# Who issues the transposing transfers of a state-space branch: sync and GpSimd in halves, or sync alone

### Which function is being tuned?

```python
def _layer(x, attn_fn, h0_re, h0_im, p):
    z = _rmsnorm(x, p['norm1_g']) @ p['w_in']
    q, k, v, u, g = jnp.split(z, [o1, o2, o3, o4], axis=-1)
...
    attn, k_state, v_state = attn_fn(q, k, v, p['attn_sinks'])
    ssm, h_re, h_im = _s5_branch(u, h0_re, h0_im, p)
    g_attn, g_ssm = jnp.split(gates, 2, axis=-1)
    mixed = g_attn * (attn @ p['w_attn_o']) + g_ssm * (ssm @ p['w_ssm_o'])
    x = x + mixed @ p['w_out']
    hdn = jax.nn.relu(_rmsnorm(x, p['norm2_g']) @ p['w_up'])
    x = x + (hdn * hdn) @ p['w_down']

def _s5_branch(u, h0_re, h0_im, p):      # u: 512 channels = 32 groups of 16
...
    _, _, h_re, h_im = lax.associative_scan(_combine, (a_re, a_im, x_re, x_im), axis=0)
...
    y = jax.nn.gelu(y).astype(u.dtype)
    y = y * jax.nn.sigmoid(y @ p['w_glu'] + p['b_glu'])
```

### Which lines change?

GpSimd no longer issues any of the turning transfers; the sync engine issues all 16 (in the last block 32) of each turn one after the other. The semaphores and their counts stay as they were, and so do the order of TensorE's work and the data moved.

```diff
@@ sp_program: turn_u
-                for i in range(2):
+                for i in range(4):
                     for d in range(4):
                         sp.dma_start(out=UP[32 * d:32 * d + 32, i::4, 0:128],
-                                     in_=u_home(b)[32 * i:32 * i + 32, :, 128 * d:128 * d + 128]).then_inc(up_in, 16)
+                                     in_=u_home(b)[32 * i:32 * i + 32, :, 128 * d:128 * d + 128]).then_inc(up_in if i < 2 else up_in2, 16)
...
@@ sp_program: the branch's output, after w.wait_ge(yg_done, ...)
-                    for i in range(2):
+                    for i in range(4):
                         for d in range(4):
                             sp.dma_start(out=UY[32 * i:32 * i + 32, :, 128 * d:128 * d + 128],
-                                         in_=UP[32 * d:32 * d + 32, i::4, 0:128]).then_inc(yg_in, 16)
+                                         in_=UP[32 * d:32 * d + 32, i::4, 0:128]).then_inc(yg_in if i < 2 else yg_in2, 16)
...
@@ pool_program
-            def turn_u(b):
...
@@ pool_program: block
                 load_to(l, b, "so1")
-
-                w.wait_ge(yg_done, n.up("yg", 5 if b == 3 else 4))
-                if b > 0:
-                    w.wait_ge(mm_done, NUM[l, b - 1, "so", 7, 0])
-                for i in range(2, 4):
-                    for d in range(4):
-                        pool.dma_start(out=UY[32 * i:32 * i + 32, :, 128 * d:128 * d + 128],
-                                       in_=UP[32 * d:32 * d + 32, i::4, 0:128]).then_inc(yg_in2, 16)
...
                 load_to(l, b, "gs3")
                 if b < 3:
-                    turn_u(b + 1)
                     load_to(l, b + 1, "kv")
                     load_to(l, b + 1, "q0")
...
@@ pool_program, per layer
                 phases(l)
-                turn_u(0)
```

More of the change, by code:

```diff
@@ L500, in turn_u @@
                     w.wait_ge(yg_in2, n.at("yg_in"))
-                for i in range(2):
+                for i in range(4):
                     for d in range(4):
                         sp.dma_start(out=UP[32 * d:32 * d + 32, i::4, 0:128],
-                                     in_=u_home(b)[32 * i:32 * i + 32, :, 128 * d:128 * d + 128]).then_inc(up_in, 16)
+                                     in_=u_home(b)[32 * i:32 * i + 32, :, 128 * d:128 * d + 128]).then_inc(up_in if i < 2 else up_in2, 16)
                         if b == 3:
                             sp.dma_start(out=UP[32 * d:32 * d + 32, i::4, 128:144],
-                                         in_=u_home(b)[32 * i:32 * i + 32, :, 512 + 16 * d:528 + 16 * d]).then_inc(up_in, 16)
+                                         in_=u_home(b)[32 * i:32 * i + 32, :, 512 + 16 * d:528 + 16 * d]).then_inc(up_in if i < 2 else up_in2, 16)
             for l in range(L):
@@ L541, in sp_program @@
                         w.wait_ge(mm_done, NUM[l, b - 1, "so", 7, 0])
-                    for i in range(2):
+                    for i in range(4):
                         for d in range(4):
                             sp.dma_start(out=UY[32 * i:32 * i + 32, :, 128 * d:128 * d + 128],
-                                         in_=UP[32 * d:32 * d + 32, i::4, 0:128]).then_inc(yg_in, 16)
+                                         in_=UP[32 * d:32 * d + 32, i::4, 0:128]).then_inc(yg_in if i < 2 else yg_in2, 16)
                             if b == 3:
                                 sp.dma_start(out=UY[32 * i:32 * i + 32, :, 512 + 16 * d:528 + 16 * d],
-                                             in_=UP[32 * d:32 * d + 32, i::4, 128:144]).then_inc(yg_in, 16)
+                                             in_=UP[32 * d:32 * d + 32, i::4, 128:144]).then_inc(yg_in if i < 2 else yg_in2, 16)
                     n.up("yg_in", 256 if b == 3 else 128)
@@ L1753, in load_to @@
                 load(PLACE["a", l, b, name] + 1)
-            def turn_u(b):
-                w.wait_ge(u_out, n.up("u", 4 * len(subs_of(b))))
-                if b > 0:
-                    w.wait_ge(yg_in, n.at("yg_in"))
-                    w.wait_ge(yg_in2, n.at("yg_in"))
-                for i in range(2, 4):
-                    for d in range(4):
[L1763 to L1767, removed]
             def phases(l):
```

### What did one profiled run look like?

How to read it: one execution, slowest core, us unless ns; L and a number is a source line. 1 busy time by engine, 2 the same in 40 slices (tenths; PEclk the granted TensorE clock), 3 DMA queues, 4 the chain that set the end, 5 groups by cost and what they waited for, 6 DMA issues and landing times.

```text
span 2331.5 us, 33925 instructions; the slowest of 8 cores (2304.8 to 2331.5 us)
## 1 busy us (share of the span) xinstructions
PE 1868.5 (80%) x10878; PEld 1025.2 (44%) x10878; DVE 1215.3 (52%) x2249; ACT 695.9 (30%) x1185; POOL 695.4 (30%) x959
## 2 busy tenths in 40 slices
PE   0357788888667999999943588887877589999998
PEld 0143343445433555555522434343555245555554
DVE  2957575755433444444476667574663244444444
ACT  1234444443222111111132336352522411111111
POOL 2601313140311333333353031313104113333332
PEclk9769899998878999999966599999988789999999
DMA  8425733342240255452111043334324202222224
GB/s 209 135 54 107 183 107 111 109 115 85 70 99 1 38 85 87 83 82 46 37 55 55 1 118 109 109 109 110 99 82 96 54 12 42 39 37 37 37 37 149
DMA packets 82890, 188.19 MB, mean 81 GB/s; under 512 B 32544, under 2 KB 35360, under 8 KB 82528
## 3 DMA queue, kind: packets, MB, share of 16 engines
q0 software_dynamic: 43568, 143.85, 27.3%
q1 hardware_dynamic: 39152, 42.18, 5.7%
HBM read 214.96 MB, written 36.73 MB: 108 GB/s over the span
## 4 chain that ended last, share of the span: by engine, by line
PE 62%; DVE 17%; ACT 6%; issue 6%; DMA 3%; SPq 3%; POOLq 1%; POOL 1%; DVEq 0%; ACTq 0%
PE PS L597 56%; DVE a_R L1244 4%; SPq L544 2%; DVE XN L1247 1%; DMA a_UY<-a_UP 1%; DVE b_XN L1247 1%; POOLq L462 1%; DMA ident<-c_ident 1%; ACT SQ L973 1%; PE PS L607 1%; PE PS L702 1%; DVE a_Ma L1244 1%; PE PS L629 1%; DVE t_BX L1244 1%; DVE a_Xc L1431 1%
## 5 line engine op out<-in xcount | busy, mean ns | idle before, releaser
L1244 DVE TENSOR_TENSOR X<-X,PS 128x512 f32<-128x512 f32 (+2 forms) x720 | 426.2, 594 | 535.3 <-PE PS L597 526.2
L597 PE MATMUL PS<-XN,wr 128*128 128x512 bf16 (+2 forms) x2512 | 526.8, 366 | 147.8 <-DVE a_KT L1247 68.3
L597 PE MATMUL PS<-b_H,wr 128*128 128x512 bf16 (+1 forms) x2560 | 483.2, 348 | 20.2 <-DVE X L1244 19.9
L1858 POOL TENSOR_TENSOR b_H<-b_R 128x512 bf16<-128x512 bf16 (+1 forms) x320 | 284.4, 889 | 660.6 <-ACT b_R L1198 660.5
L597 PEld LDWEIGHTS PS<-XN,wr 128*128 128x128 bf16 x2512 | 252.0, 102 | 383.7 <-issue 181.8
L1198 ACT ACTIVATE b_R<-PS 128x512 bf16<-128x512 f32 (+1 forms) x320 | 167.2, 523 | 787.3 <-PE PS L597 779.4
L597 PE MATMUL PS<-b_XN,wr 128*128 128x288 bf16 (+1 forms) x2048 | 359.8, 334 | 14.4 <-DVE b_XN L1247 14.4
L597 PEld LDWEIGHTS PS<-b_H,wr 128*128 128x128 bf16 x2560 | 249.4, 99 | 240.5 <-issue 39.6
L597 PEld LDWEIGHTS PS<-b_XN,wr 128*128 128x128 bf16 x2048 | 201.0, 98 | 166.2 <-issue 19.0
L1750 POOL DMA_DIRECT2D wr<-wab x154 | 82.4, 537 | 544.9 <-PE PS L597 465.3
L597 PE MATMUL PS<-a_GA,wr 128*128 128x512 bf16 (+2 forms) x640 | 133.9, 363 | 4.0 <-POOL a_GA L1838 4.0
(11 more groups left out here) (181 smaller groups left out, 1906.2 us busy)
## 6 DMA issues: line engine op xcount, KB each, us to landing
wr<-wab POOLq DMA_DIRECT2D x154, 512.0 KB, 4.2
wr<-wf POOLq DMA_DIRECT2D x64, 512.0 KB, 6.7
wr<-wa POOLq DMA_DIRECT2D x22, 512.0 KB, 10.2
wab<-wr SPq DMA_DIRECT2D x22, 512.0 KB, 9.4
wab<-wa POOLq DMA_DIRECT2D x22, 512.0 KB, 5.3
yt<-X SPq DMA_DIRECT2D x3, 2048.0 KB, 8.1
X<-xt SPq DMA_DIRECT2D x2, 2048.0 KB, 19.9
X<-xt SPq DMA_DIRECT2D x1, 2304.0 KB, 30.3
```

Source lines behind the costliest of these rows:

```text
L597: mm = pe.matmul(out, lhsT=lh, rhs=rh, start=(i == 0), stop=(i == m))
L1244: return dve.tensor_tensor(out=out, in0=a, in1=b, op=o)
L1858: pool.tensor_tensor(out=B["H%d" % (x % 2)][:, j, 0:wd], in0=R[:, 0:wd], in1=R[:, 0:wd], op=ALU.mult).then_inc(hf_done, 1)
```

### How fast was the old version?

| what | value |
|---|---|
| time, median of 3 runs | 2458.53 us |
| the three runs | 2461.18, 2458.53, 2330.49 us |
| the profiled execution | 2332.82 us |
| its span on the slowest core | 2331.5 us |
| TensorE matmul busy | 1868.5 us, 80% |
| VectorE busy | 1215.3 us, 52% |
| ScalarE busy | 695.9 us, 30% |
| GpSimd busy | 695.4 us, 30% |
| DMA queue of GpSimd (q0) | 43568 packets, 143.85 MB, 27.3% of 16 engines |
| DMA queue of sync (q1) | 39152 packets, 42.18 MB, 5.7% of 16 engines |
| chain that ended last | PE 62%, DVE 17%, ACT 6%, issue 6%, DMA 3%, SPq 3%, POOLq 1% |

### What was predicted before the run?

TensorE's waits for both turns were taken to bound the kernel, paying later landings in full: +36 and about +20 us, together +56 to +65 us, giving 2518 us on the median, 2392 us on the lowest, range 2375 to 2555 us.

### What happened to the run time?

The kernel now needs 3.0% more time.

The changed kernel takes 1.030 times as long as before (95% interval 1.027 to 1.034), some 70 us more. Its three undisturbed times are 2396.8, 2399.5 and 2402.7 us, those of before 2327.9 and 2330.5 us; both kernels also have executions that are 1.5 to 11% longer than their fastest, with a lower clock on one die, and these are left out of the comparison but not out of the median over four runs, 2463.16 us.

What follows compares the result with a forecast made beforehand.

Steps and rivals of the forecast that it cites:

- The mechanism: Ahead of the gating and next block's state-space matmuls: TensorE waits; at the first already in all eight blocks, 41.3 us.
- The sum: Both turns over all blocks: branch output +36 us, u about +20 us, together +56 to +65 us.
- The term for the clock: TensorE's matmuls behind longer waits: sixteen gating matmuls took 4.97 us, not 3.61; about 1 us each once more.
- the gain in the first block: Branch output, block 0 of layer 0: lands at about 238 against 238.9 us (-1), GpSimd's delay behind weight loads gone.
- The strongest way to the other side: GpSimd's half landed late in most blocks, behind weight loads: turns end 2 to 3 us later, about +30 us, 2489 median.
- What GpSimd saved: GpSimd's saved issuing: worth little, since none of TensorE's listed waits names a weight load; no size given.

### Why was the prediction right, and the step that failed?

**The main cause, stated outright.** The turning transfers are small and TensorE waits for the last of each set, so a turn lasts as long as its issuing plus one landing. A sync issue takes 0.63 us here, for 32 KB, 16 KB and 4 KB alike. Two engines issued eight each at the same time; now one issues sixteen (thirty-two in the last block). Averaged over the eight cores of the profiled executions, TensorE's wait for the turned branch output went from 39.6 to 80.0 us and its wait for the turned u from 9.1 to 28.5 us: 59.8 us of the 75.1 us by which the mean span grew (2315.8 to 2390.9 us). Most of the rest, 12.6 us, is TensorE's own busy time, 1859.8 to 1872.4 us for the same matmuls at a lower granted clock.

**The mechanism was right.** The prediction said that at both places TensorE waits or nearly waits already, so that added issuing time is paid in full. Each half of the change alone shows it: with only the branch output's turn on sync alone the kernel took 2364.8 us against 2329.2 us, with only the turn of u 2353.8 us. With the whole change and the branch output's transfers cut in two besides, same bytes and twice the issues, it took 2491.7 us, 92 us more than the whole change, and the wait for the branch output was 95 us longer. With all the turning on GpSimd instead it took 2370.5 us: one issuer in place of two costs 41 us even there, and sync's slower issuing (0.63 against 0.55 us each) goes with the rest of the 70 us.

The Trainium skill, "DMA: Bandwidth & Descriptors", section "Issuing engines are not separate DMA queues", says that starting transfers from several engines saves only the time to initiate them, which is "usually small relative to the DMA itself". The first part agrees with these runs. The second does not hold here: one issue of 0.63 us stands beside some 2 to 3 us to its landing, but a batch of 16 takes 10.4 us to issue and is followed by one landing.

**The sum was right, slightly low.** Forecast were 36 us for the branch output and 20 us for u; the stretches from first issue to first use grew by 40.1 and 18.1 us in the trace. The last block's part is the largest: its turns of u went from 12.5 to 23.8 us and from 17.4 to 21.5 us (forecast +10 and +5), its branch output from 15.5 to 23.3 us and from 14.5 to 21.9 us (forecast +7 and +8). In all, +56 to +65 us were forecast and 70 us measured; 2392 us were named for the lowest time and 2396.8 us were measured. The 2518 us named for the median was too high; it came out at 2463.2 us. Without block 0 of layer 0 the branch output's part was forecast at 37 us and grew by 35.6 us, so that this one block makes this part come out low.

**The term for the clock was too small.** About 1 us was allowed behind each longer wait, at most 9 us in all. The rest of the mean growth, 75.1 - 59.8 = 15 us, is not in those two waits, and 12.6 us of it are matmuls that took longer: their number is the same, and the mean granted clock of the eight cores went from 0.908 to 0.896. The loss is seen behind the longer waits: these are the windows that start a little before the gating matmuls (the first that read the turned branch output) of block 2 in layer 0, before and after (from, to, length, busy time of TensorE and its weight loads, VectorE, ScalarE and GpSimd, then granted clock, DMA share, GB/s).

```profile
463.00:500.00 37.00, 28.37 (x151) 13.79 (x148) 18.11 (x26) 13.52 (x23) 24.60 (x35) 0.95 0.44 122
```

```profile
483.00:530.00 47.00, 27.28 (x140) 13.65 (x140) 15.88 (x25) 12.03 (x21) 13.69 (x13) 0.79 0.25 56
```

The clock goes between its levels of 2.4 and 1.2 GHz, and its mean over this window is 0.79 with the end of a wait of 6.85 us and all of one of 13.32 us in it, against 0.95 with waits of 1.61 and 3.46 us. Sixteen gating matmuls took 3.61 us in three of the six ordinary blocks before, and 5.0 to 6.1 us in all six after. No run held the clock fixed; the 12.6 us are read from the two traces.

**The step that failed is the gain in the first block.** It was forecast that block 0 of layer 0 would gain 1 us, since its half on GpSimd was late (8 us after its last issue) from sharing a queue with weight loads. It lost 4.5 us (13.5 to 18.0 us; 13.0 to 17.0 us in the mean of the eight cores). The half that was late was sync's. These are the issues of this turn before, with the median time from issue to landing:

```profile
a_UY<-a_UP SPq DMA_DIRECT2D x8, 32.0 KB, 7.5
a_UY<-a_UP POOLq DMA_DIRECT2D x8, 32.0 KB, 6.4
```

GpSimd's half had landed whole at 236.1 us and sync's at 238.5 us, 7.2 us after its last issue, and TensorE started at 238.9 us. So nothing was to be gained by taking GpSimd's half away, and sync's slow issuing and landing now hold for all sixteen: they took 14.0 us to issue, against 10.4 us in block 2.

What makes this block slow goes with the weight loads beside it. With all the turning on GpSimd, in the same queue as the loads, no load was issued during the turn and the stretch took 11.2 us. With the branch output alone moved to sync, one was, and it took 14.1 us. With the whole change there were two, and it took 18.0 us. In the mean of the eight cores it is 11.4, 14.0 and 17.0 us, with the same number of loads issued during the turn on each; the first of the three also has the faster issuer, the other two differ in that load alone. These are GpSimd's load issues in the last two kernels, the whole change first; the turn runs from 229.0 to 247.1 us and from 225.9 to 240.1 us:

```profile
231.26 0.53 POOL L1750 DMA_DIRECT2D wr<-wa  x1 [2.99 <-PE PS L597]
234.72 0.53 POOL L1750 DMA_DIRECT2D wr<-wab  x1 [2.93 <-PE PS L597]
```

```profile
228.18 0.53 POOL L1750 DMA_DIRECT2D wr<-wa  x1 [2.99 <-PE PS L597]
...
244.80 0.56 POOL L1750 DMA_DIRECT2D wr<-wab  x1
```

As long as GpSimd has a half of u's turn to issue, it waits for the branch output and holds the next load back; freed of it, it issues that load of 512 KB 5.7 us into the turn. So the change itself brought it there. The busy share of the DMA engines does not tell the two apart: it is 0.87 in the first of these windows of the kernel after (blocks 0 and 1) and 0.88 over the same stretch with the branch output alone moved. No run took the loads away altogether.

```profile
229.00:247.00 18.00, 5.11 (x24) 2.14 (x22) 0.00 (x0) 2.75 (x4) 1.05 (x2) 0.70 0.87 169
356.00:368.00 12.00, 5.23 (x25) 2.16 (x22) 0.06 (x1) 2.75 (x4) 1.05 (x2) 0.92 0.71 175
```

**The strongest way to the other side did not happen.** It held that GpSimd's half was the late one in most blocks, so that each turn would end only 2 to 3 us later, some 30 us in all. Its condition did not hold either: in the trace before, sync's half is the last to land in all eight blocks, on every core, by 0.2 to 6.9 us. In blocks 1 and 2 of layer 0 the branch output came 4.9 and 5.2 us later. In blocks 0 and 1 of layer 1, though, it came only 2.6 us later: there sync had taken 6.4 and 5.8 us for its eight and the landing came 3.4 and 3.5 us behind, so part of what the change costs was already in the time before, as the forecast of +2 and +3 us had it.

**What GpSimd saved gained nothing.** It was forecast to be worth little. Its busy time fell by 88 us, but TensorE's listed waits name no weight load before or after, and the waits for its adds stayed at 4.0 us in both. In block 0 of layer 0 its free time cost some 3 us, by the load that it issued sooner.

### What carries over to other kernels?

Where a consumer waits for the last of a batch of small transfers, count the issues by one engine times the time of one issue; for transfers of 2 to 32 KB, as here, bytes come second, and cutting one in two doubles its issuing time. Two engines issuing halves at the same time are worth half of that issuing time per batch, even if both feed the same DMA engines, and even if one of them is busy with weight loads. Before moving issues off an engine to unload it, look whether anything on the chain waits for that engine, and what it will issue sooner once it is free.

### What did the runs show of the hardware that was not expected?

- The time of a sync issue did not depend on size among the turning transfers: the median instruction was 0.587 us for 32 KB, 0.587 us for the 4 KB pieces, and 0.595 us for 16 partitions in place of 32. With the gap behind it one took 0.63 us. It is not one time for all transfers: the 512 KB copies `wab<-wr` were issued by sync in 0.32 us in the median (kernel before), and what sets the time was not found.
- GpSimd issued these transfers faster than sync (0.548 us each, 8.7 us for sixteen against 10.4 us). From issue to landing the median for the branch output was 1.8 us with GpSimd alone and 2.9 us with sync alone, but for u's ordinary transfers in the same two runs 1.8 and 1.9 us, so that outside the slow stretches only the issuing differs. The Trainium skill, "DMA: Bandwidth & Descriptors", section "Issuing engine by pattern", calls the sync and scalar path generally faster; for these strided SBUF-to-SBUF pieces the measurement is the other way round, and it decides here.
- Single sync issues took up to 1.9 us among neighbours of 0.59 us, and sixteen in block 0 of layer 0 took 14.0 us. What holds them up was not found.
